# First tap of each convolution in a state-space scan, on ScalarE instead of VectorE

### Which function is being tuned?

```python
def depthwise_conv_centred(u, w, bias):
    pad = (w.shape[0] - 1) // 2          # 5 taps, pad 2
    out = lax.conv_general_dilated(u, w[:, None, :], window_strides=(1,), padding=[(pad, pad)],
                                   feature_group_count=u.shape[-1], ...)
    return out + bias

def ssd_mixer(xBC, z, dt_raw, ...):
    xBC = jax.nn.silu(depthwise_conv_centred(xBC, conv_w, conv_b))
    xs, bm, cm = ...                     # 2048, 512 and 512 features
    ...
    y = y_fwd + y_bwd + ssd_D[:, None] * xf
    return rms_norm(y * jax.nn.silu(z), ssd_norm_w)

# M = CB * exp(segsum(A)), with cs = cumsum(A)
# y_diag = M X;  states = B (decay X);  y_off = C prev exp(cs), each in both directions
```

### What was edited?

The middle tap with the bias, x * w[2] + b, which VectorE computed from the bank into a temporary as the first of five operations, is computed by ScalarE (Identity with a scale and a bias for each partition). VectorE waits for it and adds the four other taps. In the steps of the scan ScalarE takes the tap of x after the first of M's two exponentials, and those of B and C right before its wait for their last tap.

```diff
+            def conv_middle(name):
+                q, i = CONV_AT[name], conv_column(name)
+                tile_in(name)
+                if q >= 2:
+                    act.wait_ge(conv_done, q - 1)
+                A(t[q % 2][:, :], gb(name)[:, :], ACT.Identity, scale=cwh[:, 2 * 24 + i:2 * 24 + i + 1],
+                  bias=cwh[:, 5 * 24 + i:5 * 24 + i + 1]).then_inc(conv_1, 1)
+
             def conv_act(name):
                 q = CONV_AT[name]
-                tile_in(name)
                 wait_evac(act, name)
...
+            conv_middle(("B", 0))
             conv_act(("B", 0))
+            conv_middle(("C", 0))
             conv_act(("C", 0))
...
+            conv_middle(("xs", 0))
             conv_act(("xs", 0))
...
                     if r % 2:
                         a.settle()
                         A(Dm[:, r - 1:r + 1, :], Dm[:, r - 1:r + 1, :], ACT.Exp, scale=-1.0).then_inc(ed_ready, 1)
+                        if r == 1 and i + 1 < PAIRS:
+                            conv_middle(("xs", i + 1))
...
                     else:
+                        if name[0] != "xs":
+                            conv_middle(name)
                         conv_act(name)
...
 (VectorE, conv_taps)
-                wait_tile(ve, name)
-                v(V.tensor_scalar(out[:, :], src[:, :], cwh[:, 2 * 24 + i:2 * 24 + i + 1],
-                                  cwh[:, 5 * 24 + i:5 * 24 + i + 1], ALU.mult, ALU.add))
-                v.settle()
+                ve.wait_ge(conv_1, q + 1)
                 for n, j in enumerate((0, 1, 3, 4)):
```

More of the change, by code:

```diff
@@ L387, in build @@
         csb_in, e_ready, ed_ready = sem("cs_in"), sem("C_decay"), sem("M_exp")
+        conv_1 = sem("conv_first_tap")
         conv_th, conv_done, z_th = sem("conv_tanh"), sem("conv_done"), sem("z_tanh")
@@ L609, in _, with conv_column @@
                 A(aH[:, k, :], t[k % 2][:, :], ACT.Identity, bias=modc[:, k:k + 1]).then_inc(hiA, 1)
+            def conv_column(name):
+                return {"xs": name[1], "B": 16 + name[1], "C": 20 + name[1]}[name[0]]
+            def conv_middle(name):
[5 more added lines that the diff above has]
+                  bias=cwh[:, 5 * 24 + i:5 * 24 + i + 1]).then_inc(conv_1, 1)
             def conv_act(name):
                 q = CONV_AT[name]
-                tile_in(name)
                 wait_evac(act, name)
```

### Where does the old version spend its time?

The page is one execution under the profiler, slowest core; times in us unless marked ns, Lnnn a source line. Parts: engine busy times, 40 slices in busy tenths (PEclk is TensorE's granted clock), DMA queues, the critical chain, the costliest instruction groups (busy, mean ns, idle before and its releaser), DMA issues. The chain is left out here.

```text
span 1756.3 us, 24027 instructions
## 1 busy us (share of the span) xinstructions
PE 1647.7 (94%) x8428; PEld 1362.2 (78%) x8428; DVE 1017.1 (58%) x1357; ACT 736.8 (42%) x1347; POOL 776.7 (44%) x548
## 2 busy tenths in 40 slices
PE   4889999999898999999989999999999799899998
PEld 4667888888686788888868888888887587677776
DVE  4778899989659795565341221122588624357652
ACT  2366556656434443222243333334576344323322
POOL 1235556565447210555634444445544363234433
PEclk9999999999999999999999999999999899799998
DMA  7233344333232000565423333333332232111212
GB/s 291 66 99 109 108 127 126 121 98 120 91 84 76 27 13 27 197 219 204 139 71 103 91 102 96 97 96 92 89 87 82 78 96 79 42 49 54 60 35 68
DMA packets 76390, 171.58 MB, mean 98 GB/s; under 512 B 8256, under 2 KB 8640, under 8 KB 72960
## 3 DMA queue, kind: packets, MB, share of 16 engines
q1 hardware_dynamic: 69120, 133.62, 25.9%
q10 hardware_dynamic: 7168, 36.57, 5.9%
HBM read 167.93 MB, written 2.23 MB: 97 GB/s over the span
## 5 line engine op out<-in xcount | busy, mean ns | idle before, releaser
L534 POOL TENSOR_TENSOR w_lo<-w_raw,w_hi 128x512 fp32r<-128x512 f32 x459 | 685.0, 1513 | 710.9 <-ACT w_hi L576 710.6
L1003 PE MATMUL bank<-a_hi,w_hi 128*128 128x512 f32 x1040 | 418.4, 402 | 16.4 <-DVE a_lo L1505 8.5
L1005 PE MATMUL bank<-a_hi,w_lo 128*128 128x512 f32 x1040 | 409.1, 393 | 0.0
L1004 PE MATMUL bank<-a_lo,w_hi 128*128 128x512 f32 x1040 | 408.8, 393 | 0.0
L576 ACT ACTIVATE w_hi<-w_raw 128x512 fp32r<-128x512 f32 x459 | 263.0, 620 | 157.2 <-PE bank L1005 139.3
L1003 PEld LDWEIGHTS bank<-a_hi,w_hi 128*128 128x128 f32 x1040 | 197.5, 190 | 67.0 <-issue 15.6
L1003 PE MATMUL bank<-b_hi,w_hi 128*128 128x512 f32 x600 | 238.1, 397 | 0.6 <-POOL w_lo L534 0.6
L1005 PE MATMUL bank<-b_hi,w_lo 128*128 128x512 f32 x600 | 235.9, 393 | 0.0
L1004 PE MATMUL bank<-b_lo,w_hi 128*128 128x512 f32 x600 | 235.8, 393 | 0.0
L1005 PEld LDWEIGHTS bank<-a_hi,w_lo 128*128 128x128 f32 x1040 | 197.6, 190 | 42.7
L1004 PEld LDWEIGHTS bank<-a_lo,w_hi 128*128 128x128 f32 x1040 | 197.9, 190 | 41.5 <-issue 1.9
(11 more groups left out here) (324 smaller groups left out, 2531.0 us busy)
## 6 DMA issues: line engine op xcount, KB each, us to landing
w_raw<-ws SPq DMA_DIRECT2D x459, 256.0 KB, 2.7
cs_rows<-cs_scratch ACTq DMA_DIRECT2D x16, 1024.0 KB, 5.2
ada_piece<-ada ACTq DMA_DIRECT2D x16, 1024.0 KB, 5.4
ada_piece<-ada SPq DMA_DIRECT2D x8, 1024.0 KB, 15.0
x_stream<-x SPq DMA_DIRECT2D x1, 2048.0 KB, 17.5
x_stream<-x ACTq DMA_DIRECT2D x1, 2048.0 KB, 8.4
out<-x_stream SPq DMA_DIRECT2D x8, 256.0 KB, 2.2
rope_table<-rope ACTq DMA_DIRECT2D x1, 512.0 KB, 3.3
```

The costliest lines, as they stand in the source:

```text
L534: nc.gpsimd.tensor_tensor(wlo[b][:, :], raw[n % RAW_RING][:, :], r32(whi[b][:, :]), ALU.subtract)\
L1003: mm(out, lh, rh, start=first, stop=False)
L1004: mm(out, lh, rl, start=False, stop=False)
L1005: return mm(out, ll, rh, start=False, stop=last)
```

### What were the times without the change?

| | |
|---|---|
| time, median of 3 runs | 1753.2 us (1742.91 to 1756.93) |
| profiled execution | 1758.12 us, its span 1756.3 us |
| TensorE busy | 1647.7 us (94%) |
| VectorE busy | 1017.1 us (58%) |
| ScalarE busy | 736.8 us (42%) |
| GpSimd busy | 776.7 us (44%) |
| first taps (L1559) | 24 of 796 to 811 ns, from 59.4 to 436.9 us |

### What did the forecast say?

VectorE was taken to bound the scan's first four steps, TensorE the fifth to about the fifteenth. Terms +4.2, +4, +1 and -1.5 were called about +7 us, cut to +5 for slack: 1758 us, range 1748 to 1768.

### Did it help?

The kernel now needs 1.1% more time.

| | before | after |
|---|---|---|
| time, median | 1742.91 us (1742.02 to 1756.93, 5 runs) | 1769.42 us (1764.18 to 1770.3, 5 runs) |
| profiled execution, its span | 1758.12 us, 1756.3 us | 1769.42 us, 1767.6 us |
| ratio | | 1.0107, 95% interval 1.0071 to 1.0143 |

The change made the kernel slower by about one per cent. The first three runs of the kernel before had the median of 1753.2 us, and two more, both at 1742 us, moved it to 1742.91. Single runs of it lie 15 us apart, so the two medians give a larger difference (26.5 us) than the two profiled executions (11.3 us), and the ratio with its interval lies between the two. The profiles can be compared step by step, and the following is about those 11.3 us unless it says otherwise.

A forecast was written before the change was run, and what follows sets the result against it.

The forecast's parts named there:

- a slowdown of over 1%: Whole kernel: slower by over 1% was given 0.09, within 1% 0.88, faster by over 1% 0.03.
- VectorE waits for ScalarE: At the scan's convolutions: ScalarE takes its tap late, so VectorE's four others start 0.9 us (x) or 1.2 us (B) later.
- ScalarE's pass at 0.63 us: Each tap moved to ScalarE was priced like its tanh on a tile of the same size, 0.63 us.
- the first group of steps, +4.2 us: First four scan steps, where VectorE sets the pace: late hand-offs cost 2 x 0.9 + 2 x 1.2 us.
- the steps in the middle, +4 and +1: Later scan steps: about 1 us in each of four B or C steps, +4; small bank waits, +1.
- the start, -1.5: Before the scan: idle ScalarE takes two taps of the chain early, giving 1.5 us back.
- taken off for slack: On the sum: slack may swallow some of about +7 us, so +5 was said.

### Why was the prediction right about the sign and too small?

**The main cause** is the late hand-off. ScalarE, in order, reaches the tap of x behind M's first exponential and the tap of B or C behind a rounding of weights, when VectorE is already waiting: VectorE was relieved of 19.2 us and waited 38.8 us. Putting the same 24 ScalarE passes earlier in ScalarE's order cut that wait to 18.2 us and the loss in steps 1 to 15 of the scan from 12.28 to 5.45 us, and brought the time back to 1750.8 us beside 1753.25 us of the kernel before (ratio 0.9995, 0.9969 to 1.0021). Adding 21 ScalarE passes of 0.80 us that nobody waits for to the kernel before cost nothing that shows (ratio 0.999, 0.9966 to 1.0015). Of the 5.45 us that were left, 4.3 fall on the steps with B or C, whose tap still stood behind weight rounding, and 1.3 on TensorE's half clock in step 2, of which step 3 gave back little. The change as made has the ratio 1.0107, 1.0071 to 1.0143.

The forecast said this and gave it +5 us: 1758 us, in a range up to 1768. The profiled execution is 11.3 us longer and the median 1769.42 us, above the range; a slowdown of over 1%, which was given 9%, is what the ratio shows, though its interval reaches below 1%.

**Right: VectorE waits for ScalarE.** The forecast had 0.9 us for x and 1.2 us for B, from the order of two rows of ScalarE; measured 0.99 and 1.29 us. It priced ScalarE's pass at 0.63 us, that of the tanh. It took 0.76 us, but began 0.10 us before the exponential ahead of it had ended (149.97 against 150.07 us), so the two errors nearly cancel. The Trainium skill, "ScalarE: Activation LUTs", section "What ACT_TABLE_LOAD costs", says that each operand with one value per partition adds about 93 ns to an instruction with immediate scale and bias; the tanh here has immediates, the tap has two such operands. The spare pass from SBUF took 0.80 us against the tanh's 0.63, 0.17 us more for its two operands, which agrees with that page.

**Mis-sized: the first group of steps, +4.2 us.** With the steps counted from 0, these are steps 0 to 3. The term was two steps with a tap of x alone at 0.9 us and two with B or C at 1.2 us. The two with B or C (steps 2 and 3) lost 1.29 us each to the hand-off, as forecast. The two with x alone (steps 0 and 1) lost 2.7 and 3.4 us (step 0 beside a run with only the three early taps on ScalarE), so the group lost some 8.7 us. Two things were left out there. VectorE's multiply of exp(cs) takes 2.29 us in these steps, in both kernels, and not the 3.38 us of the step that was read; VectorE comes to its taps a microsecond sooner, waits 2.84 us for ScalarE, and the hand-off costs 2.09 us and not 0.9. And a product of M of 1.22 us became one of 2.28 us once a GpSimd pass was in front of it, 1.05 us more in each. In step 0 VectorE's multiply started 0.5 us sooner, so the two add up to 2.7 us there. The step of the argument that failed was to take one step of the group as the measure of four, and to count a delay as if nothing else moved with it.

TensorE's half clock, which the forecast did not have either, moved more than it cost: it came in step 2 instead of step 3, 1.66 us lost in one and 1.67 gained in the other. With 0.28 us in step 1 it took 0.27 us over the three steps.

**Nearly right: the steps in the middle, +4 and +1.** The four steps with B or C lost 1.21 to 1.24 us each, 4.9 in all, and four others 0.34 to 0.39 us each, 1.5 in all; the other four lost nothing. The path was the one forecast for B and C, a last tap that frees its bank too late: TensorE's wait ahead of the tile that wants the bank, up to 0.9 us, is new in these four steps. But it takes no late tap of B or C for that. With only the taps of x handed over these steps still lost 0.92 to 0.96 us each, as the delay of x is passed down VectorE's list, and the tap of B or C itself adds 0.3 us. What was taken off for slack, 2 us, was not there to take: the slack had been counted already.

**Mis-sized the other way: the start, -1.5.** With the three taps ahead of the scan alone on ScalarE, TensorE came to the last product of the first step 2.2 to 2.5 us sooner, counted from the first pass of the norm. They are the one part of the change that gains, since ScalarE is idle there. The tap of x in step 0 took 2.66 us back. So the first step of the changed kernel ends 1.54 us early for other reasons: 0.86 us are an earlier start of the run, and 0.82 a higher clock in the step's last product (5.03 us against 5.85), which came out as 4.99, 4.99 and 5.95 us in other runs without the tap of x in that step on ScalarE. That this matches the forecast's 1.5 is luck.

**The sum.** The forecast's own terms, 4.2, 4, 1 and -1.5, add up to 7.7 us and not to about 7, and another 2 us were taken off to reach +5. Measured in this pair of profiles: an earlier start of the norm -0.86, the three early taps -2.52 (63.38 against 65.90 us), the tap of x in step 0 +2.66, the clock in step 0 -0.82, steps 1 to 3 +5.99, steps 4 to 15 +6.29, the rest of the program +0.56, together 11.3 us.

**Open.** Against the medians of the kernel before in later runs (1753.25 us of 14 and 1753.79 us of 19) the changed kernel takes 15.6 to 16.2 us more, and the steps account for 11.3. Its five runs had a mean granted TensorE clock of 0.966 to 0.971, those of the kernel before 0.967 to 0.977. The kernel with only the taps of x handed over had its five runs at 0.968 to 0.972 (1765.08 to 1771.18 us). Of the 33 later runs of the kernel before only four had 0.975 or more, so ten runs without one can be chance. A delay of about the same length, of matmuls and without any hand-off, cost 10.0 us and had two of ten runs at 0.975 and 0.978. Whether the remaining 4 to 5 us are chance or belong to the change was not settled.

### What carries over to other kernels?

Moving an operation to an idle engine turns it into a meeting of two in-order lists. Before counting what the first engine saves, look where in the second one's list the operation can stand, and compare the two times at each kind of step, the short ones too: here each tap saved VectorE 0.8 us, and still it came to the other four 1.0 to 2.1 us later than before. When the taps of x stood a few instructions earlier in ScalarE's list, the steps without B or C in the middle of the scan lost nothing. Where the second engine really is idle when the data come, as ahead of the scan, the same move gains (2.2 to 2.5 us for three taps).

### What did the runs show of the hardware that was not expected?

**A product of two SBUF tensors on VectorE has two durations.** The multiply by CB (128x1024, fp32) takes 1.22 us, or 2.28 to 2.32 us. In step 1 of the kernel after the rows read as if the two engines took turns: GpSimd's subtraction of two SBUF tensors is there from 132.28 to 134.64 us, the first product beside it takes its usual 1.22 us (to 133.5), and the second, started at 133.44, ends at 135.72, which is 1.08 us after GpSimd's end. In the kernel before, the second product (132.90 us) started ahead of GpSimd's instruction (133.19 us), took 1.22 us, and GpSimd's took 2.66. In the sixteen steps the long duration comes seven times in the kernel before, nine times in the kernel after and never in the kernel in which ScalarE's taps stood earlier in its list, and each time a GpSimd subtraction had started ahead of the product. The seven lie where TensorE does not wait for M and cost nothing; of the nine, two are in steps 0 and 1, where it does. That the two engines take turns is a reading of these rows and was not tried by itself. The views of the line in the first group, first of the kernel after, then of the one with the earlier taps, give the shortest, median and longest of each in ns:

```profile
L1698 DVE TENSOR_TENSOR M<-M,CB_b x5: 1218/2278/2314, 110.0 to 208.9; 128x1024 f32<-128x1024 f32 x5
```

```profile
L1700 DVE TENSOR_TENSOR M<-M,CB_b x5: 1218/1218/1220, 108.5 to 200.6; 128x1024 f32<-128x1024 f32 x5
```

So a shift of a microsecond or less between two engines put an operation of VectorE behind one of GpSimd, and it took nearly twice as long. The Trainium skill, "GPSIMD Engine Reference", section "Specifications", says that GpSimd's SBUF interfaces are shared with VectorE and contend with instructions that have two SBUF inputs; both operations here have two, and these traces agree, with 1.22 against 2.28 us.

**The clock of one later stage goes with which run is quick.** Executions of one kernel differ by 15 us, and their mean granted clock goes with it: the kernel before took 1741.86 and 1743.5 us at 0.977 and 1756.35 to 1756.97 us at 0.971. Two profiles that lie 8.5 us apart (the kernel before, 1756.3 us, and the one with ScalarE's taps earlier, 1747.8 us) differ behind the scan in one place, 990 to 1070 us after its end; the other executions have only their mean clock to show. The windows of 20 us, of the same stage counted from the end of the scan; the first number behind GpSimd's busy time is the granted clock. First the kernel before, then the one with the taps earlier:

```profile
1477.70:1497.70 20.00, 20.00 (x89) 16.85 (x90) 4.82 (x9) 4.51 (x9) 5.04 (x4) 0.85 0.20 51
1497.70:1517.70 20.00, 15.38 (x54) 11.77 (x53) 5.69 (x10) 8.62 (x14) 5.06 (x4) 0.83 0.19 54
1517.70:1537.70 20.00, 16.38 (x63) 12.54 (x61) 7.08 (x12) 4.81 (x9) 2.29 (x2) 0.67 0.05 14
```

```profile
1478.60:1498.60 20.00, 18.39 (x95) 15.34 (x96) 7.78 (x14) 6.13 (x13) 5.04 (x4) 1.00 0.19 56
1498.60:1518.60 20.00, 15.59 (x66) 12.10 (x66) 7.62 (x13) 9.85 (x17) 6.38 (x5) 1.00 0.22 65
1518.60:1538.60 20.00, 17.77 (x81) 14.29 (x82) 7.54 (x10) 5.20 (x10) 7.85 (x7) 0.83 0.12 33
```

At 0.67 to 0.85 the stage lies for a good part at the lower level of 1.2 GHz; at 1.00 it is at 2.4 GHz. The instructions are the same. From the end of the scan to the end of the program the first took 1288.6 us and the second 1279.2 us. The profile of the kernel after has this stage at 0.84, 0.83 and 0.69, like the kernel before, so it plays no part in the 11.3 us, but a single pair of runs can gain or lose 9 us by it, almost as much as the change. What sets it going one way or the other was not tried.
